# Decoder layer: the projected input's tiles return one quad later, and one quad's activations move into the next quad

## The diff under test

`E_QUAD` goes from 2 to 3: tile n of e is loaded, squared and added in quad n + 3, for the 16 tiles in quads 3 to 18 of ph 0. In both feed-forward parts `gated` of quad 2 leaves the end of quad 2 and stands within quad 3, behind `make_c22` of quad 3 and ahead of the last four `split_t` there. All other quads keep their order, and no work is added or left out.

```diff
-E_QUAD = 2
+E_QUAD = 3
...
                     make_c22(ph, q)
                 else:
                     mix_acts(ph, 0)
+                if q == 3:
+
+                    gated(ph, 2)
                 for x in todo[3:7]:
                     split_t(ph, *x)
...
                 make_c12(ph, q)
-                gated(ph, q)
+                if q > 2:
+                    gated(ph, q)
                 if q % 2:
                     mix_acts(ph, q // 2)
```

## The computation

```python
def swiglu(h, w_gu, w_down):
    g, u = jnp.split(h @ w_gu, 2, axis=-1)
    return (jax.nn.silu(g) * u) @ w_down
...
for i in range(DEPTH):
    x = x + MACARON_WEIGHT * swiglu(rms_norm(x, ffn1_norm[i]), ffn1_w_gu[i], ffn1_w_down[i])
    ...                                       # attention and pooling mixer
    x = x + MACARON_WEIGHT * swiglu(rms_norm(x, ffn2_norm[i]), ffn2_w_gu[i], ffn2_w_down[i])
    gate = jax.nn.sigmoid(rms_norm(x, ple_norm[i]) @ ple_w_gate[i] + ple_b_gate[i])
    e = rms_norm(p[i] @ ple_w_proj[i], ple_post_norm[i])
    x = x + gate * e
```

## Where the time went without the edit

| | |
|---|---|
| time, median of 3 runs (lowest to highest) | 1685.7 us (1685.17 to 1686.51) |
| profiled execution: its time, its span | 1685.31 us, 1683.5 us |
| busy: TensorE, VectorE, ScalarE | 1654.2 us (98%), 1198.4 us (71%), 677.4 us (40%) |
| store of mixed activations and load of the first e tile in quad 2 of ph 0, issued at | 103.46 us, 104.11 us |
| granted TensorE clock, 115 to 120, 120 to 125, 125 to 140 us | 1.00, 0.76, 0.97 |
| data moved, share of the DMA engines, 105 to 110 us and 140 to 160 us | 372 GB/s, 1.06; 269 GB/s, 0.75 |

### Profiler output for the unedited kernel

One profiled execution on the slowest core, in us unless ns is written; L12 is line 12 of the kernel. 1 busy time (PEld: TensorE's weight loads), 2 busy tenths in 40 slices (PEclk: granted clock), 3 DMA queues, 4 the chain that ended last, 5 costly groups with the idle time before them and its releaser, 6 DMA issues.

```text
span 1683.5 us, 20491 instructions
## 1 busy us (share of the span) xinstructions
PE 1654.2 (98%) x7378; PEld 1346.1 (80%) x7378; DVE 1198.4 (71%) x1736; ACT 677.4 (40%) x1095; POOL 295.3 (18%) x333
## 2 busy tenths in 40 slices
PE   7989999999999999998999999999999999999998
PEld 5878888888888887776777888888888888888887
DVE  6988887877755778576665698777766764666763
ACT  7533343333344445245644343333322334434431
POOL 0022332433100000034140003323343200000000
PEclk9999999999999999999999999999999999999999
DMA  9148777777679765343345406677455349876465
GB/s 320 38 175 315 281 276 269 268 272 254 228 231 360 234 194 169 117 164 121 100 152 196 153 23 218 242 256 265 185 188 200 120 160 327 289 252 190 152 218 175
DMA packets 135241, 351.12 MB, mean 209 GB/s; under 512 B 12604, under 2 KB 54245, under 8 KB 126821
## 3 DMA queue, kind: packets, MB, share of 16 engines
q1 hardware_dynamic: 119160, 297.59, 51.4%
q0 software_dynamic: 12672, 46.14, 7.8%
q10 hardware_dynamic: 3308, 6.08, 1.0%
HBM read 245.42 MB, written 105.92 MB: 209 GB/s over the span
## 4 chain that ended last, share of the span: by engine, by line
PE 84%; DVE 6%; ACT 2%; DMA 1%; issue 1%; SPq 0%; ACTq 0%; DVEq 0%
PE bank L880 27%; PE bank L882 27%; PE bank L881 27%; ACT probs L1471 1%; DVE probs L1938 1%; DVE qb L1926 1%; DVE probs L1949 1%; PE bank L1142 1%; PE bank L1131 1%; DVE dn_lo L1760 1%; PE bank L1090 0%; DMA e_acc<-e_dram 0%; DMA d_f<-wdc 0%; ACT dn_hi L1281 0%; DVE hn L1543 0%
## 5 line engine op out<-in xcount | busy, mean ns | idle before, releaser
L880 PE MATMUL bank<-h_hi,t_hi 128*128 128x512 f32 x704 | 275.0, 391 | 2.9 <-ACT p L1264 2.9
L1760 DVE TENSOR_TENSOR dn_lo<-d_f,dn_hi 128x1024 fp32r<-128x1024 f32 x154 | 185.2, 1221 | 125.3 <-ACT dn_hi L1281 124.9
L882 PE MATMUL bank<-h_hi,t_lo 128*128 128x512 f32 x704 | 274.0, 389 | 0.0
L881 PE MATMUL bank<-h_lo,t_hi 128*128 128x512 f32 x704 | 274.0, 389 | 0.0
L880 PE MATMUL bank<-dn_hi 128*128 128x512 f32 x616 | 241.4, 392 | 1.1 <-DVE dn_lo L1760 1.0
L881 PE MATMUL bank<-dn_lo,dn_hi 128*128 128x512 f32 x616 | 239.8, 389 | 0.0
L882 PE MATMUL bank<-dn_hi,dn_lo 128*128 128x512 f32 x616 | 239.8, 389 | 0.0
L1281 ACT ACTIVATE dn_hi<-d_f 128x1024 fp32r<-128x1024 f32 x154 | 160.3, 1056 | 162.2 <-DMA d_f<-in_wd 86.5
L861 POOL TENSOR_TENSOR wdr<-wdr 128x256 f32<-128x256 f32 x176 | 174.4, 991 | 245.2 <-DMA wdr<-in_wd 234.8
L880 PE MATMUL bank<-c_hi,t_hi 128*128 128x512 f32 x544 | 212.2, 390 | 2.4 <-DVE c L1622 2.4
L881 PE MATMUL bank<-c_lo,t_hi 128*128 128x512 f32 x544 | 212.4, 390 | 0.0
(11 more groups left out here) (159 smaller groups left out, 2391.4 us busy)
## 6 DMA issues: line engine op xcount, KB each, us to landing
raw<-in_gu SPq DMA_DIRECT2D x44, 1024.0 KB, 5.3
d_f<-actc SPq DMA_DIRECT2D x154, 256.0 KB, 3.5
actc<-acts SPq DMA_DIRECT2D x20, 1792.0 KB, 6.8
w_hi<-hl SPq DMA_DIRECT2D x52, 512.0 KB, 4.2
w_lo<-hl SPq DMA_DIRECT2D x52, 512.0 KB, 5.3
wdr<-in_wd POOLq DMA_DIRECT2D x44, 512.0 KB, 4.9
wdc<-wdr POOLq DMA_DIRECT2D x44, 512.0 KB, 3.5
d_f<-wdc SPq DMA_DIRECT2D x88, 256.0 KB, 3.3
```

Source lines behind the costliest of these rows:

```text
L880: pe.matmul(ps, whi, vhi, start=first, stop=False, skip_group_check=onto)
L881: pe.matmul(ps, whi, vlo, start=False, stop=False, skip_group_check=onto)
L882: return pe.matmul(ps, wlo, vhi, start=False, stop=last, skip_group_check=onto)
L1760: dve.tensor_tensor(dn_lo[slot][:, :], d_f[slot][:, :], plain(dn_hi[slot][:, :]), ALU.subtract).then_inc(dn_split, 1)
```

## Expected

The prediction took TensorE (98% busy) as the bound. Quad 4 of the first part would start 7.3 us earlier (5.3 idle, some 2 low clock and restarts), giving 1678.5 us, between 1677.0 and 1681.8.

## Measured

The edit hardly moved the run time (-0.46%).

The changed kernel takes 1678.25 us (median of 4 runs, 1677.25 to 1679.27) against 1686.11 us for the kernel before, measured again beside it (4 runs, 1685.17 to 1687.36). The ratio is 0.9954, with a 95% interval from 0.9938 to 0.997: 7.9 us faster.

What follows compares the result with a forecast made beforehand.

Steps and rivals of the forecast that it cites:

- Two holes, each from a hold on another engine: Quad 3, first feed-forward part: P2 waits 2.85 us through ScalarE's hold, Q3 2.39 us through VectorE's; the change removes both.
- Why the tile was late: ScalarE stands 11.51 us on the first e tile, whose load was issued right behind the 1,792 KB store.
- The times within quad 3: First part: `gate1` about 106.5, `copy_p1` 107, `make_c22` about 113, e tile 114 to 115, quad 4 at 118.65 us.
- The sum: First part: quad 4 starts at 118.65 instead of 125.97, 7.3 us gained, with nearly nothing given back later.
- low clock and restarts: Quad 3 of the first part: some 2 us of the 7.3 us, beside 5.3 us idle.
- Nothing in the second part: VectorE waits for the store there but TensorE doesn't, so the moved `gated` brings nothing.
- The way to the other side: First part: e tile later than thought, `gate1` of quad 3 and quad 4 slip, hole reopens; about 1690 us.

## Looking back

### Why the prediction was right

The main cause of the 7.9 us, of which it gives 6.2 to 7.35, is that TensorE no longer stands in quad 3 of the first feed-forward part, where before it waited ahead of P2 and of Q3, the fifth and the last of the quad's seven products: quad 4 starts at 118.62 us instead of 125.97, 7.35 us earlier (6.2 us against a second trace of before, where it started at 124.79), and the whole of it needs both parts of the change. With the e tiles later alone quad 4 started at 121.09, with the activations moved alone at 121.85, and the timed gains were 2.7 us and 1.6 us.

- **Two holes, each from a hold on another engine: right.** The forecast said that ScalarE stands on the first e tile and VectorE on the store of activations, and that each makes its own hole, VectorE's being drawn out by the late `gate1` (1.13 us more). Each part alone left the other's hole: 2.35 us in front of Q3, released by VectorE, with the tiles later; 2.86 us in front of P2, released by ScalarE, with the activations moved.
- **Why the tile was late: right.** It was put down to its load being issued right behind the 1,792 KB store. With the load issued ahead of the store the tile was squared in quad 2 without a wait and the kernel took 1678.17 us. Behind the store the load was also issued late, at 104.11, when ScalarE had already stood for 3.9 of its 11.51 us; the forecast didn't tell this from the transfer, nor does a run. The Trainium skill, page "DMA: Bandwidth & Descriptors", section "Queues, rings and completion order", says that each DMA engine takes the descriptors of a ring in their order; the trace agrees: the 256 KB tile issued at 104.11, behind the store, was used at 111.73, 0.64 us after the store had released VectorE. A load that merely shared the engines with the store would land late too, and no run here tells the two apart.
- **The times within quad 3: right to about half a microsecond.** `gate1` was put at 106.5 and came at 106.32, `copy_p1` at 107 and 106.86, `make_c22` at about 113 and 112.43, the e tile at 114 to 115 and 114.55, quad 4 at 118.65 and 118.62.
- **The sum: 7.3 us against 7.9 measured in the medians**, 1678.5 us against 1678.25. The forecast took the whole 7.3 us of the one trace as the gain: 5.3 us of holes (the two waits add up to 5.24) and some 2 us of low clock and restarts. The low clock is the soft term. In a second trace of the kernel before it came behind the first hole, was hidden by the second wait and quad 4 lost 6.2 us, so that the gain is 6.2 or 7.3 us by where the clock falls. The single trace couldn't show that, and the range held it.
- **That it came within 0.25 us of the median is in part luck.** A stretch of the mixer, which no part of the forecast dealt with, took 152.5 to 154.6 us from trace to trace, by its granted clock. Over the whole execution the granted clock was 0.999 or 1.000 in all four timed runs of the changed kernel, but 0.994 to 0.999 in 21 runs of the kernel before, and 0.996 to 0.999 in five runs with the change in the first part alone, which took 1679.62 us. So some of the 7.9 us can come from that stretch, up to about 2; how much of the medians' difference does is open.
- **Nothing in the second part: right.** With the second part left in its old order the kernel took 1679.62 us; VectorE stood 3.09 us on the store there, TensorE was busy throughout, and from the last score product of the mixer to the end that kernel had 782.7 us against 782.9 with the whole change.
- **The way to the other side did not come.** A late e tile in quad 3 was feared; the wait was 0.57 us, and no hole opened a quad later.

Where I did err was in an expectation: I put the hole that the late tiles alone would leave at 4.5 us, and it was 2.35. I had moved the end of VectorE's wait forward by 1.2 us only and had kept its slow operations behind it. In the trace of before the time from the first `add_t` to `make_c22` of quad 3 was 113.52 to 120.77, 7.25 us; with the tiles later alone it was 111.79 to 117.42, 5.63 us. The 1.6 us are three operations of VectorE that took some 0.55 us longer each, all beside GpSimd's work on the down weights; what lengthens them was not tested.

### What to carry to other kernels

Read a hole by its two ends: what the engine waited for, and what held the engine it waited for; here both led back to one store of 1.8 MB, once through a small load queued behind it and once through the reuse of its source. Where two engines that feed TensorE are held at the same time, taking one hold away shows only part of the gain, as the other one still sets the next hole; for the whole gain both have to go. An instruction whose wait is long but whose result is needed late belongs behind the work that TensorE needs next, and a small load belongs ahead of a large store or a quad behind it.

### What the runs showed of the hardware

- **Where the clock falls differs between executions of one program.** In the kernel before the granted clock was 0.76 from 120 to 125 us in one trace and 0.68 from 115 to 120 us in another: behind the second of its two waits (2.85 and 2.39 us) in the one, behind the first (3.26 us) and ahead of the second (0.80 us) in the other. Slow matmuls started 0.43 us apart, the others 0.227: the two levels, 1.2 and 2.4 GHz. The Trainium skill, page "TensorE: Matmul & The Clock Gate", section "What's actually happening", names these two states of the clock and says that activity releases the throttle; the trace agrees on the two levels. In three traces with one hole, of 2.35, 2.43 or 2.86 us, no slow matmul followed it. Two traces had slow ones, and in one of them a single hole, of 3.26 us, was enough. These are five traces, and no rule is drawn from them.
- **A second stretch does the same.** In the mixer, 780 to 820 us, TensorE's small products leave it often idle, and the granted clock there was 1.00 in four traces (before, the change, the late tiles alone, the load ahead of the store), 0.96 in one and 0.91 in three. From the second copy of k to the last score product it took 152.5 or 152.6 us in the first four and 153.3 to 154.6 us in the others, that is up to 2 us in a stretch that no edit touches. The kernel before had 152.5 in one trace and 154.6 in the other, so it is not a matter of the kernel alone; whether an edit makes the long case rarer is not shown. Rows of the k tile, of the change and of the kernel with the first part alone (first and last start):

```profile
L1131 PE MATMUL bank<-k_sb,q_sb x128: 272/376/480, 739.8 to 892.5; 64*128 64x256 f32 x112, 64*128 64x128 f32 x16
```

```profile
L1131 PE MATMUL bank<-k_sb,q_sb x128: 272/376/792, 740.4 to 895.1; 64*128 64x256 f32 x112, 64*128 64x128 f32 x16
```

The longest of these matmuls took 0.792 us in the slow case and 0.480 us in the other. A single trace can thus be 2 us off from another of the same kernel, which is about as much as either half of this change brought in the medians.
